# A decoder layer on 8 cores: the attention and FFN weights are cast to bf16 in DRAM earlier in the program, and loaded from there

## The chip, the cores and the metric

The kernel runs on the 8 cores of one Trainium2 chip. All cores run the same program on different tokens and do not exchange data. The metric is the device time in microseconds (us) of the slowest core.

## The reference

One layer of a decoder: x is (2, 8192, 1024), mem is (2, 256, 1024), all float32. Three sub-layers, each with an RMSNorm before it and an RMSNorm on its result before the residual addition:

1. Token mixing: one projection of 1024 to 2048 columns; half of it goes through a gated MLP with causal mixing in chunks of 128 tokens, half through a short convolution and a linear recurrence over the sequence; both are normed and go through one 1024x1024 projection (w_out).
2. Cross-attention: 4 heads of 256 into the 256 memory tokens, with w_q (1024x1024), w_kv (1024x2048) and w_o (1024x1024).
3. SwiGLU FFN: `(silu(h @ w_gate) * (h @ w_up)) @ w_down` with 2816 hidden columns.

```python
h = h + rms_norm(token_mixer(rms_norm(h, n_pre_mix), ...), n_post_mix)
h = h + rms_norm(mem_cross_attention(rms_norm(h, n_pre_x), rms_norm(mem, n_mem), w_q, w_kv, w_o), n_post_x)
h = h + rms_norm(swiglu(rms_norm(h, n_pre_ffn), w_gate, w_up, w_down), n_post_ffn)
```

All weights come as float32 in DRAM. The kernel multiplies in bf16.

## The kernel before, in words

Every core owns 2048 tokens. Since the recurrence runs over the whole sequence, a core also runs the recurrent branch over up to 6144 tokens that lie before its own. Tokens lie along the free axis, features on the partitions. Activations are float32 in DRAM and SBUF; what goes into a matmul is bf16. The program has four stages, one after the other:

- **The prefix stage** (`p_tile`, 12 tiles of 512 tokens, two buffer sets): load of x (2 MB, `load_x`, L560), norm, the recurrent branch's projection, convolution, gates and scan (L637). It needs one quarter of w_in (columns 1024 to 1535).
- **The mix stage** (`mix_tile`, 8 tiles of 256 tokens, three sets): load of x (1 MB a tile), the whole token mixer, the residual, a store to a DRAM tensor h1d (L789).
- **The attention stage** (`att_tile`, 8 tiles of 256 tokens, three sets): before its tiles, the norm of mem and the matmuls for K (kT) and V (vv); each tile loads from h1d (L829) and stores to h2d (L863).
- **The FFN stage** (8 tiles of 256 tokens): each tile loads from h2d (L917), runs 22 pairs of gate and up groups of 8 matmuls each, then the down projection with 22 matmuls a group, and stores outT (L954).

Between the stages all SBUF is given to other tensors. So there is a barrier (`kb.barrier`: bar1 at L695, bar_m at L796, bar2 at L870): the first writer of a buffer of the next stage waits for every instruction and transfer of the program before it. For that reason the weights of the attention stage (w_q, both halves of w_kv, w_o: 4.2 million elements) and those of the FFN (8.65 million) are loaded behind the barriers, at L799 to L802 and L900 to L911. These loads are issued from the POOL queue and cast float32 to bf16 on the way to SBUF. Loads of x, h1d, h2d and mem, and the stores, are issued from the SP queue and do not cast. The early weights (w_in in four parts, w_out) are loaded by casting transfers at the program's start.

Order. The program first lists operations with the buffers that they read and write. `KB.schedule` (L106) then plays them through with an estimated cost each, and fixes the order of instructions of every engine and queue: of the operations of an engine whose inputs are there, the one that can start first goes next, and between equals the one listed first. Transfers in this play do not share bandwidth. On the chip each engine runs its fixed list in order, and waits at each instruction for the semaphores of what it depends on. The generators of two or three tiles are interleaved by `run_pipelined` (L655), with a hook (`p_hook`) that is called when a new tile begins. So the instruction list of ScalarE (ACT) mixes tiles: the squares of a later tile's norm (L503) stand ahead of evacuations of an earlier tile's matmuls.

The weight tensors are single dependencies: a gate group waits for both halves of w_gate (`B_wg + B_xn_t`, L937), an up group for both halves of w_up. Each queue hands out semaphores in turn, 20 on SP and 12 on POOL; a transfer waits for the earlier one that had the same semaphore.

Of the kernel before, what the change touches and what calls it, by code (L numbers as in the profile page):

```python
# [7 lines left out]
BF16 = mybir.dt.bfloat16  # L8
# [5 lines left out]
D = 1024  # L14
# [7 lines left out]
DFF = 2816  # L22
# [268 lines left out]
def bufs(n, name):  # L291
    return [Buf(f"{name}{i}") for i in range(n)]


def build_program():
    nc = bass.Bass("TRN2", target_bir_lowering=False)

    def din(name, shape):
        return nc.dram_tensor(name, shape, F32, kind="ExternalInput").ap()
# [4 lines left out]
    w_q_d = din("w_q", [D, D])  # L304
    w_kv_d = din("w_kv", [D, 2048])
    w_o_d = din("w_o", [D, D])
    w_gate_d = din("w_gate", [D, DFF])
    w_up_d = din("w_up", [D, DFF])
    w_down_d = din("w_down", [DFF, D])
# [8 lines left out]
    outT = nc.dram_tensor("outT", [D, SEG], F32, kind="ExternalOutput").ap()  # L318
    h2d = nc.dram_tensor("h2d", [D, SEG], F32).ap()
    h1d = nc.dram_tensor("h1d", [D, SEG], F32).ap()  # L320

    with ExitStack() as st:
        TOTAL = 211968
# [3 lines left out]
        kb = KB(nc, st)  # L327
        pe, act, dve, pool, sp = kb.pe, kb.act, kb.dve, kb.pool, kb.sp
# [109 lines left out]
        w_q = ar.alloc([KC, D], BF16, "w_q")  # L438
        w_o = ar.alloc([KC, D], BF16, "w_o")
        kT = ar.alloc([8, 256], BF16)  # L440
        vv = ar.alloc([2, 1024], BF16)
        wkvK = ar.alloc([KC, D], BF16, "wkvK")
        wkvV = ar.alloc([KC, D], BF16, "wkvV")
# [3 lines left out]
        B_wq, B_wo, B_kT, B_vv, B_wkvK, B_wkvV = Buf("w_q"), Buf("w_o"), Buf("kT"), Buf("vv"), Buf("wkvK"), Buf("wkvV")  # L447
# [28 lines left out]
        def TT(eng, out, in0, in1, op, reads, writes):  # L476
            kb.op(eng, lambda e: e.tensor_tensor(out=out, in0=in0, in1=in1, op=op), reads, writes, cost=dcost(out), tag='tt')  # L477
# [57 lines left out]
        def wload(dst, src, wr, extra=()):  # L535
            kb.dma(pool, lambda e: e.dma_start(out=dst, in_=src.rearrange("(k p) c -> p k c", p=128)), writes=wr,  # L536
                   cost=3.0 + dst.free_size() * 128 * 4 / 250e3, extra_deps=extra)
# [117 lines left out]
        def run_pipelined(make_gen, n_tiles, lag, hook=None, k=2):  # L655
            gens, count, nxt = [], {}, 0
            while nxt < n_tiles or gens:
                if nxt < n_tiles and (len(gens) == 0 or (len(gens) < k and count[gens[-1][0]] >= lag)):
                    gens.append((nxt, make_gen(nxt)))
                    count[nxt] = 0  # L660
                    nxt += 1
                    if hook is not None:
                        hook(nxt)
                for tt, g in list(gens):
                    try:
                        next(g)
                        count[tt] += 1
                    except StopIteration:
                        gens.remove((tt, g))
# [15 lines left out]
        def p_hook(nxt):  # L685
            if nxt == 2:
                wload(w_in[:, :, 0:512], w_in_d[:, 0:512], [B_win[0]])
                wload(w_in[:, :, 512:1024], w_in_d[:, 512:1024], [B_win[1]])
                wload(w_in[:, :, 1536:2048], w_in_d[:, 1536:2048], [B_win[3]])
                wload(w_out, w_out_d, [B_wout])  # L690
                kb.dma(sp, lambda e: e.dma_start(out=lng, in_=lnrow_d[:, 0:512]), writes=[B_ln])
                kb.dma(sp, lambda e: e.dma_start(out=lnb, in_=lnrow_d[:, 512:1024]), writes=[B_ln])
        run_pipelined(p_tile, N_PRE, LAG_P, p_hook)

        bar1 = kb.barrier(sp)  # L695
        for b_ in M_bufs:
            b_.writer = bar1
        MB = MS[2]
        kb.dma(sp, lambda e: e.dma_start(out=MB.gv[:, 0, :], in_=wsT_d), writes=[MB.B_gv[0]])
        kb.dma(sp, lambda e: e.dma_start(out=MB.gv[:, 1, 0:128], in_=cmask_d), writes=[MB.B_gv[1]])  # L700
        for h in range(4):
            TT(dve, wsm[:, h, :], MB.gv[:, 0, h * 128:(h + 1) * 128], MB.gv[:, 1, 0:128], ALU.mult,
               [MB.B_gv[0], MB.B_gv[1]], [B_wsm])
        kb.dma(sp, lambda e: e.dma_start(out=MB.gu[0:1, 0:2, :].rearrange("p a b -> p (a b)"), in_=bsrow_d),
               writes=MB.B_gu[0:2])
        kb.op(dve, lambda e: e.tensor_copy(out=bsrow[0:1, :], in_=MB.gu[0:1, 0:2, :].rearrange("p a b -> p (a b)")),
# [89 lines left out]
        bar_m = kb.barrier(sp)  # L796
        for b_ in A_bufs:
            b_.writer = bar_m
        wload(w_q, w_q_d, [B_wq])  # L799
        wload(wkvK, w_kv_d[:, 0:1024], [B_wkvK])  # L800
        wload(wkvV, w_kv_d[:, 1024:2048], [B_wkvV])
        wload(w_o, w_o_d, [B_wo])  # L802
        kb.dma(sp, lambda e: e.dma_start(out=mt, in_=memT.rearrange("(k p) n -> p k n", p=128)), writes=B_mt)
        for _ in rms_stats(AS[2], lambda c: mt[:, c, :], B_mt, KC, ones1024, lambda c: msq[:, c, :], B_msq):
            pass
        r, rb = AS[2].last_r
# [67 lines left out]
        wg = ar.alloc([KC, DFF], BF16, "wg")  # L874
        wu = ar.alloc([KC, DFF], BF16, "wu")
        wd = ar.alloc([FC, D], BF16, "wd")
        B_wg, B_wu, B_wd = bufs(2, "wg"), bufs(2, "wu"), Buf("wd")
# [21 lines left out]

        half = DFF // 2  # L900
        for hf in range(2):
            kb.dma(pool, lambda e, hf=hf: e.dma_start(  # L902
                out=wg[:, :, hf * half:(hf + 1) * half],
                in_=w_gate_d[:, hf * half:(hf + 1) * half].rearrange("(k p) c -> p k c", p=128)),
                writes=[B_wg[hf]], cost=26.0)
            kb.dma(pool, lambda e, hf=hf: e.dma_start(
                out=wu[:, :, hf * half:(hf + 1) * half],
                in_=w_up_d[:, hf * half:(hf + 1) * half].rearrange("(k p) c -> p k c", p=128)),
                writes=[B_wu[hf]], cost=26.0)
        kb.dma(pool, lambda e: e.dma_start(out=wd, in_=w_down_d.rearrange("(k p) c -> p k c", p=128)), writes=[B_wd],  # L910
               cost=50.0)  # L911
        out_tokens = []
        NFT = SEG // NF

# [16 lines left out]
        for t in range(NFT):  # L931
# [19 lines left out]
            for _ in postnorm_res(FS, lambda oc: hh[:, oc, :], B_hh, lambda oc: fyg[:, oc, :], B_fyg,  # L951
# [3 lines left out]
                out=outT[:, t * NF:(t + 1) * NF].rearrange("(k p) n -> p k n", p=128), in_=hh), reads=B_hh, cost=8.0)  # L955
# [70 lines left out]
```

How the kernel before makes its waits and increments, by code:

```python
            def body(e_):  # L255
                for waits, o in plans[eng.name]:
                    for s, v in waits:
                        e_.wait_ge(s, v)
                    if o.fn is None:
                        continue
                    ins = o.fn(e_)
                    ins.then_inc(o.sem, 16 if o.is_dma else 1)
```

## Time and profile before

| | |
|---|---|
| time, median of 2 runs | 1895.65 us (1837.28 and 1954.03) |
| the profiled execution's own time | 1834.22 us |
| its span on the slowest core (core 6) | 1832.7 us |
| spans of the 8 cores | 1790.8 to 1832.7 us |
| busy: PE (matmul), PEld (weight load), DVE, ACT, POOL | 61%, 45%, 50%, 49%, 1% of the span |
| DMA moved, mean | 111.58 MB, 61 GB/s |

The profile is of one execution on its slowest core. PE is TensorE, DVE is VectorE, ACT is ScalarE, POOL is GpSimd, SP is SyncE; the letter q behind one (SPq) means its queue of DMA issues. A helper records most operations, so most instructions carry the helper's line: L461 is every matmul of a group, L470 every ACT operation, L477, L481, L484 and L488 the DVE ones. The name mem is the one SBUF tensor out of which all tiles are cut; ps is PSUM. The stages lie, on core 6, at 0 to 494 us (prefix), 494 to 921 (mix), 927 to 1232 (attention) and 1238 to 1833 (FFN). A row of a timeline has start, duration, engine, line, operation, output <- input, and in brackets how long the engine sat idle before it and what it waited for; neighbours of one form are merged (x11). Bytes of a casting transfer are counted as written, that is in bf16.

### The profile page before, as it was taken

What the parts mean: (1) busy time and instruction counts of PE and PEld (TensorE: products, weight loads), DVE (VectorE), ACT (ScalarE), POOL (GpSimd) and SP (SyncE); (2) the same over time, 40 slices, a digit from 0 to 9 for tenths busy, and PEclk for the clock granted to TensorE, in tenths of its full rate; (3) what the DMA queues carried; (4) which work ended last, traced back from release to release, by engine and by line L of the source; (5) the groups of instructions that cost most, each with busy time, mean ns of one, the idle gap of its engine ahead of it and who ended that gap; (6) DMA issues with size and microseconds to landing.
All of it is one profiled execution on the core that took longest, in us unless ns stands there. A gap on an engine that the chain in (4) does not pass through costs nothing.

```text
span 1832.7 us, 25333 instructions; the slowest of 8 cores (1790.8 to 1832.7 us)
## 1 busy us (share of the span) xinstructions
PE 1112.2 (61%) x8296; PEld 825.8 (45%) x8296; DVE 917.5 (50%) x1938; ACT 894.0 (49%) x2081; POOL 17.2 (1%) x24
## 2 busy tenths in 40 slices
PE   0525326235076568376505968650299999999996
PEld 0202102112053445154303756540188888888885
DVE  0488888888748857857611343430023213321321
ACT  0385685685466657667512646541024343433332
POOL 1000000000000000000000000001000000000000
PEclk9957667566577679588657989885599999999998
DMA  9703113120110040030087030219941101100100
GB/s 176 139 31 92 44 49 92 21 72 1 42 35 1 1 138 1 1 115 1 16 180 127 21 119 24 93 47 174 170 82 47 47 1 48 47 24 24 47 24 24
DMA packets 81075, 111.58 MB, mean 61 GB/s; under 512 B 1585, under 2 KB 55985, under 8 KB 80946
## 3 DMA queue, kind: packets, MB, share of 16 engines
q1 hardware_dynamic: 64594, 77.98, 14.9%
q0 software_dynamic: 16352, 31.98, 10.7%
q8 instruction: 68, 1.11, 0.3%
q14 instruction: 61, 0.50, 0.1%
HBM read 116.78 MB, written 25.17 MB: 77 GB/s over the span
## 4 chain that ended last, share of the span: by engine, by line
PE 43%; DVE 21%; ACT 15%; issue 8%; another core or an unknown queue 6%; DMA 5%; DVEq 1%; ACTq 0%; SPq 0%; POOL 0%; POOLq 0%
PE ps L461 42%; ACT mem L470 13%; DVE mem L488 9%; DVE mem L477 8%; DMA mem<-w_kv 2%; DMA mem<-xsT 2%; ACT L470 2%; DVE mem L484 2%; DVE mem L637 1%; DVEq L258 1%; DMA mem<-h2d 0%; DMA h2d<-mem 0%; DVE mem L481 0%; ACTq L258 0%
## 5 line engine op out<-in xcount | busy, mean ns | idle before, releaser
L461 PE MATMUL ps<-mem 128*128 128x256 bf16 (+1 forms) x8168 | 1090.4, 296 | 680.5 <-ACT mem L470 471.5
L461 PEld LDWEIGHTS ps<-mem 128*128 128x128 bf16 x8168 | 813.5, 101 | 954.0 <-issue 794.2
L488 DVE SCALAR_TENSOR_TENSOR mem<-mem 128x256 bf16<-128x256 f32 (+3 forms) x760 | 416.1, 586 | 300.6 <-ACT mem L470 273.5
L470 ACT ACTIVATE mem<-mem 128x256 bf16<-128x256 f32 (+5 forms) x887 | 378.8, 477 | 294.1 <-DMA mem<-xsT 79.2
L470 ACT ACTIVATE mem<-ps 128x256 f32<-128x256 f32 (+2 forms) x777 | 299.7, 402 | 394.5 <-PE ps L461 333.3
L477 DVE TENSOR_TENSOR mem<-mem 128x256 f32<-128x256 f32 (+2 forms) x580 | 236.5, 437 | 105.0 <-ACT mem L470 66.9
L477 DVE TENSOR_TENSOR mem<-mem,ps 128x256 bf16<-128x256 f32 (+1 forms) x208 | 84.9, 419 | 368.1 <-PE ps L461 339.9
L470 ACT ACTIVATE mem<-ps,mem 128x256 f32<-128x256 f32 (+1 forms) x352 | 173.7, 536 | 170.2 <-PE ps L461 158.3
L470 ACT ACT_TABLE_LOAD x65 | 83.4, 1283 | 68.2 <-PE ps L461 61.8
L637 DVE TENSOR_TENSOR_SCAN mem<-mem 128x512 f32<-128x512 f32 (+1 forms) x80 | 85.2, 1065 | 0.0
L477 DVE TENSOR_TENSOR mem<-ps,mem 128x256 bf16<-128x256 f32 x64 | 24.2, 420 | 81.1 <-ACT mem L470 75.6
L484 DVE TENSOR_SCALAR mem<-mem 128x512 f32<-128x512 f32 (+1 forms) x96 | 47.7, 497 | 14.8 <-ACT mem L470 14.8
L481 DVE TENSOR_SCALAR mem<-mem 128x512 f32<-128x512 f32 (+2 forms) x83 | 32.5, 392 | 11.5 <-DMA mem<-vecs 3.0
L769 PE MATMUL ps<-mem 128*128 128x128 bf16 x64 | 15.9, 248 | 26.1 <-DVE mem L477 18.0
L750 DVE BATCH_NORM_STATS2 mem<-mem 128x6 f32<-128x512 f32 x16 | 11.0, 690 | 23.5 <-ACT mem L470 22.9
L769 PEld LDWEIGHTS ps<-mem 128*128 128x128 bf16 x64 | 6.3, 98 | 32.4 <-issue 27.9
L771 PE MATMUL ps<-mem 1*128 1x128 bf16 x64 | 15.8, 246 | 0.0
L536 POOL DMA_DIRECT2D mem<-w_q x1 | 0.9, 881 | 917.2 <-DMA h1d<-mem 917.2
L771 PEld LDWEIGHTS ps<-mem 1*128 1x128 bf16 x64 | 6.0, 93 | 6.3 <-issue 1.4
L641 DVE COPY mem<-mem 128x1 f32<-128x1 f32 x32 | 4.9, 153 | 3.2
L902 POOL DMA_DIRECT2D mem<-w_gate x2 | 1.8, 890 | 308.1 <-DMA h2d<-mem 308.1
L536 POOL DMA_DIRECT2D mem<-w_in x4 | 3.6, 923 | 0.0
(19 smaller groups left out, 16.2 us busy)
## 6 DMA issues: line engine op xcount, KB each, us to landing
mem<-xsT SPq DMA_DIRECT2D x12, 2048.0 KB, 17.8
mem<-xsT SPq DMA_DIRECT2D x8, 1024.0 KB, 7.0
h1d<-mem SPq DMA_DIRECT2D x8, 1024.0 KB, 5.0
mem<-h1d SPq DMA_DIRECT2D x8, 1024.0 KB, 5.5
h2d<-mem SPq DMA_DIRECT2D x8, 1024.0 KB, 4.4
mem<-h2d SPq DMA_DIRECT2D x8, 1024.0 KB, 5.2
outT<-mem SPq DMA_DIRECT2D x8, 1024.0 KB, 4.2
mem<-w_gate POOLq DMA_DIRECT2D x2, 2816.0 KB, 47.6
```

What stands on the lines that cost most here:

```text
L258: e_.wait_ge(s, v)
L461: ins = e.matmul(out_ap, lhsT=l, rhs=r, start=(i == 0), stop=(i == n - 1))
L470: kb.op(act, lambda e: e.activation(out=out, in_=in_, func=func, **kw), reads, writes, cost=0.2 + out.free_size() * 0.00085, tag=nm, tset= ...
L477: kb.op(eng, lambda e: e.tensor_tensor(out=out, in0=in0, in1=in1, op=op), reads, writes, cost=dcost(out), tag='tt')
L481: kb.op(eng, lambda e: e.tensor_scalar(out=out, in0=in0, scalar1=s1, scalar2=None, op0=op0), reads, writes, cost=dcost(out, 0.7), tag='ts')
L484: kb.op(eng, lambda e: e.tensor_scalar(out=out, in0=in0, scalar1=s1, scalar2=s2, op0=op0, op1=op1), reads, writes, cost=dcost(out, 0.7), t ...
L488: kb.op(dve, lambda e: e.scalar_tensor_tensor(out=out, in0=in0, scalar=scalar, in1=in1, op0=op0, op1=op1), reads, writes, cost=dcost(out, ...
L637: kb.op(dve, lambda e, c=c: e.tensor_tensor_scan(out=S.hs[:, c, :], data0=S.ta4[c], data1=S.thi4[:, c, :], initial=state[:, c:c + 1], op0= ...
L641: kb.op(dve, lambda e, c=c: e.tensor_copy(out=state[:, c:c + 1], in_=S.hs[:, c, N - 1:N]), [S.B_hs[c]], [B_state[c]], cost=0.1)
L750: kb.op(dve, lambda e, n=n: e.bn_stats(out=stt[:, 6 * n:6 * n + 6], in_=S.gv[:, n, :]), [S.B_gv[n]], [B_stt])
L769: e.matmul(ps[:, n * 128:(n + 1) * 128], lhsT=S.vtm[:, n, h * 128:(h + 1) * 128], rhs=wsm[:, h, :], start=True, stop=False)
L771: ins = e.matmul(ps[:, n * 128:(n + 1) * 128], lhsT=ones1[0:1, :], rhs=bsrow[0:1, h * 128:(h + 1) * 128], start=False, stop=True)
```

## The change

Six bf16 tensors in DRAM are added. A helper `precast` issues from the POOL queue a DRAM to DRAM transfer that casts a weight into its bf16 tensor. Those of w_q, w_kv (two halves) and w_o are listed when the third prefix tile begins and depend on nothing. Those of w_gate, w_up (two halves each) and w_down are listed behind the first barrier and depend on it. A helper `bload` issues from the SP queue a plain bf16 load into SBUF; it takes the place of the nine casting loads behind the second and third barrier, depends on its own `precast`, and has another estimated cost. The half of w_kv for K is now loaded ahead of w_q.

```diff
--- before.py
+++ after.py
@@ -318,6 +318,12 @@
     outT = nc.dram_tensor("outT", [D, SEG], F32, kind="ExternalOutput").ap()
     h2d = nc.dram_tensor("h2d", [D, SEG], F32).ap()
     h1d = nc.dram_tensor("h1d", [D, SEG], F32).ap()
+    wq_b = nc.dram_tensor("wq_b", [D, D], BF16).ap()
+    wo_b = nc.dram_tensor("wo_b", [D, D], BF16).ap()
+    wkv_b = nc.dram_tensor("wkv_b", [D, 2048], BF16).ap()
+    wg_b = nc.dram_tensor("wg_b", [D, DFF], BF16).ap()
+    wu_b = nc.dram_tensor("wu_b", [D, DFF], BF16).ap()
+    wd_b = nc.dram_tensor("wd_b", [DFF, D], BF16).ap()
 
     with ExitStack() as st:
         TOTAL = 211968
@@ -690,11 +696,38 @@
                 wload(w_out, w_out_d, [B_wout])
                 kb.dma(sp, lambda e: e.dma_start(out=lng, in_=lnrow_d[:, 0:512]), writes=[B_ln])
                 kb.dma(sp, lambda e: e.dma_start(out=lnb, in_=lnrow_d[:, 512:1024]), writes=[B_ln])
+        B_pc = {n_: Buf("pc_" + n_) for n_ in ("wq", "wo", "wkv0", "wkv1", "wg0", "wg1", "wu0", "wu1", "wd")}
+
+        def precast(dst, src_, b, extra=()):
+            n_el = src_.shape[0] * src_.shape[1]
+            kb.dma(pool, lambda e: e.dma_start(out=dst.rearrange("(k p) c -> p k c", p=128),
+                                               in_=src_.rearrange("(k p) c -> p k c", p=128)),
+                   writes=[b], cost=4.0 + n_el * 6 / 200e3, extra_deps=extra)
+
+        def bload(dst, src_, rb, wr, extra=()):
+            n_el = src_.shape[0] * src_.shape[1]
+            kb.dma(sp, lambda e: e.dma_start(out=dst, in_=src_.rearrange("(k p) c -> p k c", p=128)),
+                   reads=rb, writes=wr, cost=3.0 + n_el * 2 / 300e3, extra_deps=extra)
+
+        _p_hook0 = p_hook
+
+        def p_hook(nxt):
+            _p_hook0(nxt)
+            if nxt == 3:
+                precast(wq_b, w_q_d, B_pc["wq"])
+                precast(wkv_b[:, 0:1024], w_kv_d[:, 0:1024], B_pc["wkv0"])
+                precast(wkv_b[:, 1024:2048], w_kv_d[:, 1024:2048], B_pc["wkv1"])
+                precast(wo_b, w_o_d, B_pc["wo"])
         run_pipelined(p_tile, N_PRE, LAG_P, p_hook)
 
         bar1 = kb.barrier(sp)
         for b_ in M_bufs:
             b_.writer = bar1
+        hfc = DFF // 2
+        for hf_ in range(2):
+            precast(wg_b[:, hf_ * hfc:(hf_ + 1) * hfc], w_gate_d[:, hf_ * hfc:(hf_ + 1) * hfc], B_pc["wg%d" % hf_], [bar1])
+            precast(wu_b[:, hf_ * hfc:(hf_ + 1) * hfc], w_up_d[:, hf_ * hfc:(hf_ + 1) * hfc], B_pc["wu%d" % hf_], [bar1])
+        precast(wd_b, w_down_d, B_pc["wd"], [bar1])
         MB = MS[2]
         kb.dma(sp, lambda e: e.dma_start(out=MB.gv[:, 0, :], in_=wsT_d), writes=[MB.B_gv[0]])
         kb.dma(sp, lambda e: e.dma_start(out=MB.gv[:, 1, 0:128], in_=cmask_d), writes=[MB.B_gv[1]])
@@ -796,10 +829,10 @@
         bar_m = kb.barrier(sp)
         for b_ in A_bufs:
             b_.writer = bar_m
-        wload(w_q, w_q_d, [B_wq])
-        wload(wkvK, w_kv_d[:, 0:1024], [B_wkvK])
-        wload(wkvV, w_kv_d[:, 1024:2048], [B_wkvV])
-        wload(w_o, w_o_d, [B_wo])
+        bload(wkvK, wkv_b[:, 0:1024], [B_pc["wkv0"]], [B_wkvK])
+        bload(w_q, wq_b, [B_pc["wq"]], [B_wq])
+        bload(wkvV, wkv_b[:, 1024:2048], [B_pc["wkv1"]], [B_wkvV])
+        bload(w_o, wo_b, [B_pc["wo"]], [B_wo])
         kb.dma(sp, lambda e: e.dma_start(out=mt, in_=memT.rearrange("(k p) n -> p k n", p=128)), writes=B_mt)
         for _ in rms_stats(AS[2], lambda c: mt[:, c, :], B_mt, KC, ones1024, lambda c: msq[:, c, :], B_msq):
             pass
@@ -899,16 +932,9 @@
 
         half = DFF // 2
         for hf in range(2):
-            kb.dma(pool, lambda e, hf=hf: e.dma_start(
-                out=wg[:, :, hf * half:(hf + 1) * half],
-                in_=w_gate_d[:, hf * half:(hf + 1) * half].rearrange("(k p) c -> p k c", p=128)),
-                writes=[B_wg[hf]], cost=26.0)
-            kb.dma(pool, lambda e, hf=hf: e.dma_start(
-                out=wu[:, :, hf * half:(hf + 1) * half],
-                in_=w_up_d[:, hf * half:(hf + 1) * half].rearrange("(k p) c -> p k c", p=128)),
-                writes=[B_wu[hf]], cost=26.0)
-        kb.dma(pool, lambda e: e.dma_start(out=wd, in_=w_down_d.rearrange("(k p) c -> p k c", p=128)), writes=[B_wd],
-               cost=50.0)
+            bload(wg[:, :, hf * half:(hf + 1) * half], wg_b[:, hf * half:(hf + 1) * half], [B_pc["wg%d" % hf]], [B_wg[hf]])
+            bload(wu[:, :, hf * half:(hf + 1) * half], wu_b[:, hf * half:(hf + 1) * half], [B_pc["wu%d" % hf]], [B_wu[hf]])
+        bload(wd, wd_b, [B_pc["wd"]], [B_wd])
         out_tokens = []
         NFT = SEG // NF
 
```

## Rows read from the trace of the kernel before

**Rows 1.** Busy by stretch: PE, PEld, DVE, ACT, POOL; PEclk, DMA share, GB/s.
```profile
1232.00:1321.00 89.00, 3.73 (x16) 2.07 (x16) 3.50 (x9) 7.58 (x20) 4.85 (x5) 0.50 0.99 174
```
**Rows 2.** Chain that ended last: start, length, what.
```profile
494.09 13.02 DMA mem<-xsT
...
928.04 42.36 DMA mem<-w_kv
...
1251.58 53.49 another core or an unknown queue
```
**Rows 3.** Timeline, start of the FFN stage.
```profile
1238.26 0.98 SPq L917 DMA_DIRECT2D mem<-h2d  x2
...
1247.02 2.56 ACT L470 ACTIVATE mem<-mem 128x256 bf16<-128x256 f32 x8 [21.89 <-DMA mem<-h2d]
...
1253.43 3.26 DVE L488 SCALAR_TENSOR_TENSOR mem<-mem 128x256 bf16<-128x256 f32 x8 [21.19 <-ACT mem L470]
...
1321.07 40.76 PE L461 MATMUL ps<-mem 128*128 128x256 bf16 x352 [13.80 <-DMA mem<-w_up]
```
**Rows 4.** Timeline, start of the attention stage.
```profile
927.05 17.43 SPq L829 DMA_DIRECT2D mem<-h1d  x3
...
948.94 5.00 ACT L470 ACTIVATE mem<-mem 128x256 bf16<-128x256 f32 x16 [34.59 <-DMA mem<-h1d]
...
956.88 3.26 DVE L488 SCALAR_TENSOR_TENSOR mem<-mem 128x256 bf16<-128x256 f32 x8 [35.42 <-ACT mem L470]
...
970.53 8.81 PE L461 MATMUL ps<-mem 128*128 128x256 bf16 x64 [15.51 <-DMA mem<-w_kv]
...
984.95 1.64 ACT L470 ACTIVATE mem<-mem 128x256 bf16<-128x256 f32 x5 [14.39 <-DMA mem<-h1d]
...
987.72 10.45 PE L461 MATMUL ps<-mem 128*128 128x512 bf16 x48 [8.37 <-DMA mem<-w_kv]
...
1002.06 1.22 PE L461 MATMUL ps<-mem 128*128 128x256 bf16 x5 [3.90 <-DVE mem L488]
```
**Rows 5.** DMA by queue, 1266 to 1305 us: packets, MB, share of 16 engines.
```profile
q0 software_dynamic: 2375, 6.58, 105.5%
```
**Rows 6.** HBM traffic of the whole span, from the page.
```profile
HBM read 116.78 MB, written 25.17 MB: 77 GB/s over the span
```
**Rows 7.** DMA by queue, 148 to 169 us.
```profile
q1 hardware_dynamic: 2080, 4.19, 76.7%
```
**Rows 8.** DMA rate in 40 slices of 646 to 653 us.
```profile
GB/s 0 0 0 0 0 0 0 94 205 135 94 82 129 217 199 234 269 322 217 164 181 205 222 222 275 263 234 281 328 351 369 386 392 392 375 380 398 386 386 374
```
**Rows 9.** Timeline, start of the mix stage.
```profile
507.96 3.47 ACT L470 ACTIVATE mem<-mem 128x256 bf16<-128x256 f32 x11 [25.72 <-DMA mem<-xsT]
...
517.63 1.95 ACT L470 ACTIVATE mem<-mem 128x256 f32<-128x256 f32 x6
...
517.97 36.79 PE L461 MATMUL ps<-mem 128*128 128x256 bf16 x280 [0.91 <-DVE mem L488]
...
521.21 0.81 ACT L470 ACTIVATE mem<-ps 128x256 f32<-128x256 f32 x2
```
**Rows 10.** DMA by queue, 949 to 968 us.
```profile
q0 software_dynamic: 1217, 2.45, 79.7%
q1 hardware_dynamic: 1215, 1.23, 27.0%
```
**Rows 11.** DMA by queue, 494 to 501 us.
```profile
q1 hardware_dynamic: 1082, 1.12, 77.1%
```
**Rows 12.** DMA by queue, 1238 to 1247 us.
```profile
q0 software_dynamic: 79, 0.22, 13.0%
```
**Rows 13.** Timeline, prefix stage: loads of x, first squares, a later norm's matmuls.
```profile
57.45 5.30 ACT L470 ACTIVATE mem<-mem 128x512 bf16<-128x512 f32 x10 [25.85 <-DMA mem<-xsT]
...
74.99 3.69 SPq L560 DMA_DIRECT2D mem<-xsT  x2
...
132.30 3.57 PE L461 MATMUL ps<-mem 128*128 128x512 bf16 x8 [26.28 <-ACT mem L470]
```

## The prediction, written before the changed kernel was built

> **What bounds the kernel now.** First the busy time by stretch [rows 1]. No engine is busy over the whole span, so I looked for stretches in which none is: from 1232 to 1321 PE works 3.7 of 89 us and the DMA share is 0.99. The FFN's weights are being loaded. Next the chain of waits [rows 2]: three of its longest pieces are transfers at the heads of stages: x at 494, w_kv at 928, the FFN weights at 1251 (the chain calls them unknown; the timeline names them). Then the timelines of these heads. FFN [rows 3]: the first tile's input is there at 1247, its norm is done at 1253.43 + 3.26 = 1256.7, and the matmuls run densely only from 1321, behind w_up. Attention [rows 4]: PE works from 970.5, behind w_kv, and the stage's steady work begins at 1002. So some 83 and 75 us of stage heads are load time, and a load that is shorter gains there. Last the DMA counts, for its price.
>
> **The loads behind the barriers.** Casting loads move 6.58 MB of bf16 in 39 us, 169 GB/s, with all DMA engines busy [rows 5]. They read twice that: the 116.78 MB read [rows 6] are the float32 inputs plus h1d and h2d; so 337 GB/s are read. A plain bf16 load reads what it writes. Its rate is in no row; I bound it: 200 GB/s, all cores loading x at once in 2 KB rows 32 KB apart (4.19 MB in 21 us) [rows 7], and 392 GB/s, the plateau with SP's queue alone [rows 8]. I take 337, the rate at which all cores read these same weights.
>
> What is late next is on the same queue. SP issues in list order, and the weights are listed first: mem and the three h1d tiles stand behind 8.39 MB of weights, h2d behind all 17.30 MB, w_down too. Before, they went ahead of or beside POOL's transfers. SP's transfers landed in order: the first h1d tile let its squares start at 949, the third at 985 [rows 4]. I expect the same here.
>
> - **FFN.** Barrier 1238.3, start-up 1.5, 17.30/0.337 = 51.3, h2d 1.05 MB 3.1: the tile lands at 1294.2. From landing to the norm's end took 1256.7 - 1247.0 = 9.7, so dense matmuls from 1303.9, not 1321.1; less 0.9 for the one gate group that PE had done before. **-16 us** (at 392 GB/s -24, at 200 +21). The Trainium skill ("HBM Reference", Specifications) gives a core about 358 GB/s when both cores of a pair stream; by that estimate the load takes 48.3 us and the term is -19.
> - **Attention.** Start 927.6, weights 8.39/0.337 = 24.9, mem 3.1, first h1d tile 3.1: 958.7. From landing to xn took 956.88 + 3.26 - 948.94 = 11.2, then 64 matmuls for kT 8.8 and the stretch with vv 10.5 [rows 4]; now no weight is waited for in between: 989.2 for 1002.1. **-13 us** (392: -17, 200: +8). K before w_q and the planner's other costs may exchange kT with a tile's q: PE has both to do, 0.
> - Issue: nine issues leave POOL and nine come to SP; POOL's nine precasts cost an idle queue about 1 us each. SP may block while its queue is full, as for h1d (17.4 us for three) [rows 4]; behind it stand only the activation loads already counted. 0.
>
> **The casts in DRAM.** They run beside computation, so they cost where they delay a load that is waited for.
>
> - **Mix stage.** The five FFN casts wait for the first barrier, as do the three x loads on the chain at 494. The DMA engines serve both queues packet by packet: 1217 packets of POOL's queue against 1215 of SP's in 19 us [rows 10], though POOL's are twice as large or more; SP got 1.23 MB in 19 us, 65 GB/s. A packet of the FFN weights holds an engine for 16 x 39/2375 = 0.26 us [rows 5], a pair of packets in the attention's head 16 x 19/1216 = 0.25; scaling the weight's part to the larger row (0.19 for 2 KB, 0.06 left for SP's 1 KB) gives 0.32 a pair: 51 GB/s for x. POOL's queue starts slowly (79 packets in its first 9 us [rows 12]), so by 502 SP has moved about 1.2 MB of the 3.48 (three tiles and small tensors; 1.12 from 494 to 501 before [rows 11]); the other 2.28 need 45 us: the third tile lands at 547, not about 513. That matters, because ACT runs its list in order: the squares of tiles 2 and 3 stand before the first evacuation of tile 1, at 521.2 [rows 9]. It moves to 547 + 3.9 (8 squares of 0.32, a table load) = 551, 30 later. PE can meanwhile fill about six PSUM banks, 48 of its 280 matmuls at 0.131 = 6 us. **+25 us**, and nothing in the stage gives it back, for the tiles behind reuse these buffers. Bounds: at 65 GB/s +14; if the cast's packets take 1.5 times as long, 36 GB/s and +42; 0 if POOL starts so late that x is through.
> - Later loads of this stage (from 641) are free of it: 17.3 MB at 169 GB/s beside x end by about 615.
> - **Prefix stage.** The attention's casts follow w_out in POOL's queue, from about 66 to 165 us. The first x pair shared the DMA engines with w_in and landed 54 us after its issue [rows 13]. At that rate the pair issued at 75 lands at 129; its second norm's squares run from about 129 to 134 (matmuls of the first norm at 132.3). **0** by that row; with packets 1.5 times as long +27. No gain is possible, these loads are not waited for.
>
> **Sum.** 0 + 25 - 13 - 16 = -4: 1834.2 - 4 = **1830 us**, against the profiled execution's own 1834.22 us (span 1832.7 and 1.5 around it). That is 3 us below the lower of the two runs shown and 61 below their median; these lie 6% apart, so I count from the profiled one.
>
> **The rivals.**
>
> 1. *x is not delayed.* POOL's casts start late, or give way. For it: the slow start [rows 12]; 1.12 MB of x in the first 7 us [rows 11]. Against: the third h1d tile landed 58 us after the barrier. Time: 1834 - 29 = 1805; with loads at 392 GB/s 1834 - 41 = 1793.
> 2. *Slower: the cast is a transfer with two HBM sides.* Written bf16 goes to HBM too, 6 bytes an element for 4, so a packet holds its engine 1.5 times as long and x waits longer: mix +42, prefix +27, with the gains 1834 + 42 + 27 - 29 = 1874. It decides in favour of slower once the x packets get under about 40 GB/s at 494 and the pair at 75 lands after 134. For it: reads alone keep the engines full [rows 5]. Against: the engines read and write at once. The skill's page of HBM has the 358 GB/s as the domain's share for all traffic; by it the FFN casts would take 8.65 x 6/358 = 145 us as an estimate, against 102 by rows 5. No run so far has a DRAM to DRAM transfer.
> 3. *The plain loads run at 200 GB/s* and the activations behind them come late: 25 + 8 + 21 = +54, 1888. For it rows 7; against: those rows are 32 KB apart, the new ones follow each other.
> 4. *The load does not become shorter*: a packet costs by its number, not by the bytes read, 169 GB/s stays: attention +17, FFN +38, mix +25: 1914. Against: 392 in rows 8 with 1 KB packets.
>
> **Chances.** Forecast 0.50 (its own range 1815 to 1852), rival 1 0.22, rival 2 0.15, rival 3 0.09, rival 4 0.04. Two per cent is 37 us, about what a measurement of this kernel can tell from no change. Faster than 1797: a third of rival 1 and a little of the forecast, 0.10. Slower than 1871: half of rival 2, most of 3, all of 4 and 0.02 for what I did not see, 0.20. Within: 0.70. The range takes rival 1 to its middle and rivals 2 and 3 nearly whole: 1796 to 1888.
>
> **What would show it.** HBM read 142 MB and written 51 (25.7 more of each). At the mix stage's start: the third x tile 50 us after the barrier, and the first evacuation of tile 1 at about 551. At the attention's start ACT idle until about 32 us after the barrier, for h1d behind the weights, then PE without a gap; at the FFN's, dense matmuls 66 us after the barrier and not 83, with h2d the last to land. Wrong would make it: x landing as before (rival 1), bload rates far from 337, or h2d landing before w_down.

## The result: 6% slower, and the profile after

The changed kernel took 1951.93 us (median of 11 runs, 1937.5 to 2063.56). Ratio to the kernel before, with the interval: 1.0619 (1.0585 to 1.0652). The medians themselves (before: 1860.74 over the runs beside it) stand a little closer, because some runs on both sides were disturbed and the ratio leaves these out. The profiled execution's span is 1950.6 us on core 6, the core that was slowest before too, so the two traces compare core by core. The forecast, 1830 with a range of 1796 to 1888, was wrong.

By stage on core 6, read from the first transfer behind each barrier: prefix 492.9 to 524.9 (+32), mix 433.8 to 553.8 (+120), attention 311.6 to 300.7 (-11), FFN 594.4 to 571.2 (-23). Sum +118, the difference of the spans. So the loads behind the barriers did become shorter, and the casts cost several times what these gave.

The chain of waits of the changed kernel (start, length, what) has four long unnamed pieces:

```profile
131.05 28.25 another core or an unknown queue
...
513.66 70.60 another core or an unknown queue
...
587.90 28.14 another core or an unknown queue
619.46 52.44 another core or an unknown queue
```

The timeline names them. First the mix stage's head, which answers to [rows 9], whose barrier lay at 492.9 and lies at 524.9 here:

```profile
526.11 46.25 SPq L566 DMA_DIRECT2D mem<-xsT  x3
...
585.34 2.56 ACT L476 ACTIVATE mem<-mem 128x256 bf16<-128x256 f32 x8 [71.68 <-issue]
...
616.12 1.03 ACT L476 ACTIVATE mem<-mem 128x256 bf16<-128x256 f32 x3 [28.23 <-DMA mem<-xsT]
...
671.98 1.03 ACT L476 ACTIVATE mem<-mem 128x256 bf16<-128x256 f32 x3 [52.52 <-DMA mem<-xsT]
...
676.62 2.04 ACT L476 ACTIVATE mem<-ps 128x256 f32<-128x256 f32 x7
```

The three x tiles land about 60, 91 and 147 us behind the barrier. The last line is the first evacuation, at 151.7 behind the barrier; before it was at 28.4. PE had filled seven banks and waited, and ACT evacuates the seven in a row.

Who held the DMA engines is in the DMA counts by queue (packets, MB, share of 16 engines). From 534 to 585 us:

```profile
q0 software_dynamic: 1713, 4.77, 68.8%
q1 hardware_dynamic: 1707, 1.73, 27.3%
```

and from 616 to 672 us:

```profile
q0 software_dynamic: 2470, 5.88, 91.2%
q1 hardware_dynamic: 390, 0.39, 6.9%
```

Packet for packet, as in [rows 10], but x moves at 1.73 MB / 51 us = 34 GB/s. And in the second stretch the last 390 packets of x take 56 us.

The prefix stage, against [rows 13]: the pair of x tiles issued at 77 keeps ACT waiting 28 us, until 159. (A pair later in the stage is not awaited.)

```profile
77.01 3.69 SPq L566 DMA_DIRECT2D mem<-xsT  x2
...
159.39 5.30 ACT L476 ACTIVATE mem<-mem 128x512 bf16<-128x512 f32 x10 [28.33 <-DMA mem<-xsT]
```

The two later heads, against [rows 3, 4] (barriers at 1078.7 and 1379.4), and the DMA count of 1380 to 1427:

```profile
1110.27 5.01 ACT L476 ACTIVATE mem<-mem 128x256 bf16<-128x256 f32 x16 [43.52 <-DMA mem<-h1d]
...
1122.07 17.82 PE L467 MATMUL ps<-mem 128*128 128x256 bf16 x112 [5.71 <-DVE mem L494]
1143.62 12.24 PE L467 MATMUL ps<-mem 128*128 128x256 bf16 x96 [3.73 <-DVE mem L494]
...
1428.09 2.56 ACT L476 ACTIVATE mem<-mem 128x256 bf16<-128x256 f32 x8 [60.68 <-DMA mem<-h2d]
...
1438.12 7.12 PE L467 MATMUL ps<-mem 128*128 128x256 bf16 x39 [5.46 <-DVE mem L494]
```
```profile
DMA packets 8245, 18.57 MB, mean 395 GB/s; under 512 B 96, under 2 KB 1333, under 8 KB 8245
```

Both times the activation lands last, behind the weights, as forecast, and PE then waits for no weight any more. Dense FFN matmuls start 58.7 us behind the barrier (82.8 before). HBM traffic, against [rows 6], rose by 25.7 MB each way:

```profile
HBM read 142.47 MB, written 50.86 MB: 99 GB/s over the span
```

### The profile page after: what moved, and what is told of

Read it like the earlier page. It is cut to its first block, busy times and chain, and to the rows that moved or that the text cites. A ratio compares the mean times of both kernels' runs of the same rounds, so it can differ in the third digit from the quotient of the medians.

```text
span 1950.6 us, 25346 instructions; the slowest of 8 cores (1905.8 to 1950.6 us)
## 1 busy us (share of the span) xinstructions
PE 1115.8 (57%) x8296; PEld 827.1 (42%) x8296; DVE 917.7 (47%) x1938; ACT 894.9 (46%) x2081; POOL 17.2 (1%) x24
## 4 chain that ended last, share of the span: by engine, by line
PE 41%; DVE 18%; ACT 16%; another core or an unknown queue 11%; issue 8%; DMA 4%; SPq 2%; DVEq 1%; ACTq 0%
PE ps L467 40%; ACT mem L476 13%; DVE mem L494 9%; DVE mem L483 7%; ACT L476 2%; SPq L709 2%; DMA mem<-h2d 1%; DVE mem L490 1%; DMA mem<-xsT 1%; DMA mem<-h1d 1%; DVE mem L643 1%; DVEq L258 1%; ACTq L258 0%; SPq L836 0%
## 5 line engine op out<-in xcount | busy, mean ns | idle before, releaser
L802 PE MATMUL ps<-mem 128*128 128x128 bf16 x64 | 15.9, 248 | 25.7 <-DVE mem L483 17.6
L802 PEld LDWEIGHTS ps<-mem 128*128 128x128 bf16 x64 | 6.3, 99 | 32.0 <-issue 27.5
```

The source lines that it names most:

```text
L802: e.matmul(ps[:, n * 128:(n + 1) * 128], lhsT=S.vtm[:, n, h * 128:(h + 1) * 128], rhs=wsm[:, h, :], start=True, stop=False)
```

## The experiments

Stage times of every run below are medians over the 8 cores, read on each core from the first transfer behind each barrier, in the one profiled execution of each kernel. Where an edit leaves a stage alone, its median still differs between runs: 481 to 491 for the prefix stage, 427 to 430 (mix), 306 to 310 (attention) and 590 to 592 (FFN). "x" is the longest of the mix stage's first three x loads, from issue to landing. The last two are the kernel before with the edit shown, all others the changed kernel.

| kernel | prefix | mix | x | attention | FFN | ratio to before (95% interval) |
|---|---|---|---|---|---|---|
| before | 483 | 427 | 15 | 308 | 592 | |
| changed | 521 | 527 | 115 | 303 | 577 | 1.062 (1.059 to 1.065) |
| attention part only | 520 | 429 | 15 | 305 | 592 | 1.013 (1.005 to 1.021) |
| FFN part only | 491 | 520 | 110 | 306 | 580 | 1.040 (1.037 to 1.043) |
| FFN casts after x | 515 | 457 | 14 | 304 | 580 | 1.021 (1.018 to 1.024) |
| small cast packets | 520 | 473 | 56 | 302 | 577 | 1.029 (1.019 to 1.039) |
| half-read copies | 517 | 522 | 111 | 306 | 590 | 1.066 (1.060 to 1.072) |
| casts in gaps only | 494 | 430 | 17 | 306 | 581 | 0.993 (0.991 to 0.995) |
| casts in gaps, activations first | 490 | 432 | 17 | 279 | 535 | 0.953 (0.948 to 0.959) |
| the same and late w_in | 471 | 430 | 16 | 277 | 535 | 0.941 (0.938 to 0.945) |
| before, half dependencies | 481 | 430 | 16 | 307 | 583 | 0.996 (0.994 to 0.999) |
| before, half dependencies, late w_in | 472 | 430 | 16 | 310 | 585 | 0.985 (0.983 to 0.987) |

The theory: the whole loss is x loads that share the DMA engines with casts, and x waits one cast packet for each packet of its own. Rivals: the casts cost time wherever they lie, or x is slowed by bytes and not by packets.

**Each half alone.**

```diff
-        for hf_ in range(2):          # no FFN casts; FFN weights loaded from float32 as before
-            precast(wg_b[...], w_gate_d[...], B_pc["wg%d" % hf_], [bar1])
...
```

> Only the attention's weights are cast early and loaded as bf16; the FFN's weights are loaded as before the change. Theory (the whole loss comes from x loads that share the DMA engines with the casts): the prefix stage stays 32 us longer (barrier at about 525 us), the mix stage is as before (434 us from barrier to barrier), the attention stage 11 us shorter, the FFN stage as before: 1834 + 32 - 11 = 1855 us. Rival (the two parts hinder each other, for example by DRAM traffic that lasts): the stages do not add up, and the mix stage is more than 10 us longer though no cast runs in it.

Measured 1856.8 us, as expected: the prefix stage keeps its loss, the mix stage is as before. The other half (no attention casts):

> Only the FFN's weights are cast early and loaded as bf16; the attention's weights are loaded as before the change. Theory: prefix stage as before (barrier at 493), third x tile of the mix stage about 147 us behind the barrier, that stage 120 us longer, attention as before, FFN stage 23 us shorter: 1834 + 120 - 23 = 1931 us. Rival (the delay at the head of the mix stage needs the attention's casts too): third x tile under 100 us behind the barrier, under 1890 us.

Measured 1906.44 us, less than expected. The 147 us that I had put there were those of the changed kernel's slowest core; its median over cores is 115, and this run's is 110. So the delay at the mix stage's head needs no attention cast. The parts' excesses (24 and 73 us over the 1833 us measured beside them) stay some 20 short of the whole's, which these few runs do not resolve further.

**FFN casts behind x.**

```diff
+        def m_hook(nxt):              # called when the fourth mix tile begins
+            if nxt == 4:
+                ... precast(..., [XL[2]])   # XL: the ids of the x loads; all five casts
```

> As the changed kernel, but the five FFN casts wait until the third x tile of the mix stage has landed, instead of the first barrier alone. Theory (the 120 us are the wait for these three tiles): the third tile lands about 20 us behind the barrier, the first evacuation of a gelu 29 us behind it, and the time falls by 110 to 127 us to 1825 to 1840; if the casts, 140 to 170 us long, then meet the second trio of stores and loads some 150 us behind the barrier, up to 30 more. Rival (the casts cost the mix stage wherever they lie in it, through DRAM or SBUF contention): mix stage still over 500 us, time over 1900.

Measured 1870.69 us, mix 457. The head's 100 us are gone (x lands in 14 us), and a new wait of 29 appears where it was named as possible: the casts are still running when the first tiles are stored. SP's queue on the slowest core:

```profile
669.29 0.37 SPq L820 DMA_DIRECT2D h1d<-mem  x1
696.82 0.37 SPq L566 DMA_DIRECT2D mem<-xsT  x1
```

The store took 27.5 us, where 5 were usual, and the load of the next x tile waits for it. The run also shows the cast by itself. From 560 to 640 us nothing else moves:

```profile
q0 software_dynamic: 3142, 8.71, 101.2%
```

A packet takes 16 x 80/3142 = 0.407 us in the mean. The same rows of the same weights cast to SBUF took 0.263 [rows 5]. So a cast to DRAM costs 1.55 times a cast to SBUF; it writes 109 GB/s of bf16. Not every packet became longer: by the times of the single packets in the trace, the commonest is 0.229 us in both, but 30% of them took over 0.5 us here, and 7% in the stretch of [rows 5]. In the changed kernel's pair of 0.476 us, x's packets became longer too: by the shares of the two queues from 534 to 585 us, 0.33 us is the cast's and 0.13 is x's, which was 0.07 in [rows 10].

Read and written together, 6 bytes an element, the 109 GB/s of bf16 are 327 GB/s of HBM traffic. The Trainium skill ("HBM Reference", Specifications) gives a core effectively about 358 GB/s of its HBM's bandwidth; the measured 327 lie a little under that.

**Smaller packets.**

```diff
-            precast(wg_b[:, half], w_gate_d[:, half], ...)
+            for c0_ in range(lo_, hi_, 352):    # 512 for w_down
+                precast(dst_[:, c0_:c0_ + 352], src_[:, c0_:c0_ + 352], b_, [bar1])
```

> As the changed kernel, but the FFN casts go in pieces of 352 columns (w_down 512), so that a packet of the cast reads 1408 or 2048 bytes instead of 5632 or 4096; the bytes, the queue and the time of issue are the same. Theory A (the DMA engines take one packet from each queue in turn, so x waits for one cast packet per packet of its own): with 0.476 us a pair now, of which about 0.12 is x's own, a pair takes 0.2 to 0.25 us, the third x tile lands 45 to 75 us behind the barrier instead of 147, and the time falls to 1860 to 1885 us. Theory B (x is slow because the casts fill the HBM or the engines by bytes): the bytes are the same, the third tile lands 130 to 160 us behind the barrier, and the time stays within 20 us of 1950.

Measured 1886.25 us, x 56. Theory A holds for the division between the queues: the same bytes from the same queue, issued at the same point, and x takes half as long. On the slowest core, 531 to 571 us:

```profile
q0 software_dynamic: 4478, 3.10, 62.9%
q1 hardware_dynamic: 2606, 2.62, 41.5%
```

One packet of x in 16 x 40/2606 = 0.246 us, 66 GB/s. The turns are not strictly one to one any more: 1.7 small cast packets for each of x.

**Copies that read half.**

```diff
-    wg_b = nc.dram_tensor("wg_b", [D, DFF], BF16).ap()
+    wg_b = nc.dram_tensor("wg_c", [D, DFF // 2], F32).ap()   # scratch; copies of 704 float32 columns
```

> As the changed kernel at the mix stage's head, but the five FFN casts are plain float32 copies of half the columns into scratch that nothing reads: each packet reads 2816 bytes instead of 5632 and writes the same 2816 bytes to DRAM; the FFN weights are loaded as before the change. Theory R (a cast packet is long because of what it reads): a pair of packets takes about 0.30 us instead of 0.476, the third x tile lands 55 to 80 us behind the barrier (median of cores 115 in the changed kernel). Theory W (it is long because it writes to DRAM): the third tile lands 100 us or more behind it.

Measured 1955.77 us, x 111: by the letter theory W, but the run is inconclusive. Core 6, 527 to 567 us:

```profile
q0 software_dynamic: 1110, 6.07, 67.8%
q1 hardware_dynamic: 1107, 1.12, 25.6%
```

A copy's packet carries 6.07 MB/1110 = 5.5 KB, not 2.8: two rows went in one packet. So the bytes read per packet had not changed, those written had doubled, and a pair took 0.578 us. The run can't tell theory R from theory W.

One count fits all of these stretches: bytes of HBM traffic, read and written alike. A core moved 2 x 6.58 MB in 39 us, 337 GB/s, in [rows 5]; by the same sum it moved 323 GB/s in [rows 10], (3 x 4.77 + 1.73)/51 = 315 at the mix stage's head of the changed kernel, 327 with the cast alone, 298 with the small packets, and 331 with the copies. So the bytes go far to set the total, as theory B had it, and the turns by packet divide it: x had 11% of the total beside the large cast packets and 22% beside the small ones. Whether HBM or the DMA engines set this total, no run here separates.

**Casts where nothing is awaited.**

```diff
+            if nxt == 5: precast(wq_b, w_q_d, B_pc["wq"], [PL[3]])   # PL: x loads of the prefix stage
...                                     # nxt 7, 9, 11: K half, V half, w_o behind PL[5], PL[7], PL[9]
+            if nxt == 7: precast(wd_b, w_down_d, B_pc["wd"], [XL[5]])   # the other FFN casts behind XL[2]
```

> The change with nothing but the casts placed elsewhere: one attention cast behind every second pair of x tiles, four FFN casts behind the mix stage's third x tile, w_down's behind its sixth. Order on SP's queue and dependencies as in the change. Theory (placement alone was the loss, the gain behind the barriers is as measured): medians over the cores of 490 (prefix), 432 (mix), 303 (attention), 578 (FFN), against 483, 427, 308 and 592 before: the time 1834 - 7 = 1820 to 1830 us. Rival (the changed kernel's later stages are shorter only because the cores had drifted apart): attention and FFN as before, and over 1840.

Measured 1818.45 us: mix 430, prefix 494. Placement alone turns +6.2% into -0.7%. Of the gain behind the barriers, the FFN's 10 us stand out by these medians (15 in the changed kernel); the attention's 2 do not, and the prefix stage's 494 is hardly above the 481 to 491 that it takes without casts. Next the order on SP's queue, with the groups' dependencies:

```diff
+        # SP's loads, in words: mem, K half, h1d tile 0, V half, w_q, h1d tile 1, w_o, h1d tile 2
+        f_load(0, 4.6); f_load(1, 7.2)          # both h2d tiles ahead of the FFN weights
-                         B_wg + B_xn_t, [pbg])
+                         [B_wg[f // 11]] + B_xn_t, [pbg])                      # B_wu alike
```

> All of the change kept, but each cast placed where no load is awaited: one attention cast behind every second pair of x tiles of the prefix stage, four FFN casts behind the mix stage's third x tile, w_down's behind its sixth; on SP's queue the activations go ahead of the weights they are needed with (mem, K half, first h1d tile, V half, w_q, and so on; both h2d tiles ahead of the FFN weights); a gate or up group waits for its own half of the weight only. Theory (the loss lay in x loads behind casts, and half of the gain in activations behind weights): prefix stage 0 to 5 us longer than before, mix stage within 10 us of 427, attention 40 shorter than before, FFN 62 shorter, so 1740 us (1720 to 1770). Rival (casts beside computation cost time wherever they lie): prefix and mix stage together over 40 us longer, time over 1780.

Measured 1750.58 us. The prefix stage is 7 longer, mix 4, attention 30 shorter (40 expected), FFN 56 shorter (62 expected). What the order and the dependencies gave each was not run apart here. PE at the FFN's head on the slowest core, whose h2d loads were issued at 1207.6:

```profile
1230.04 7.32 PE L467 MATMUL ps<-mem 128*128 128x256 bf16 x48 [8.94 <-DMA mem<-wg_b]
1238.24 15.88 PE L467 MATMUL ps<-mem 128*128 128x256 bf16 x144 [0.89 <-DMA mem<-wu_b]
```

Dense from 30.6 us behind the barrier, with 2.9 us of a later gap. Then the program's own start, where casting loads lie ahead of x too:

```diff
-            if nxt == 2:
-                wload(w_in[:, :, 0:512], w_in_d[:, 0:512], [B_win[0]])        # two more parts, w_out
+            if nxt == 3:
+                wload(w_in[:, :, 0:512], w_in_d[:, 0:512], [B_win[0]], [PL[1]])
```

> As the run with casts in the gaps, and also the three parts of w_in that the prefix stage doesn't use, and w_out, are issued behind the second x tile of the prefix stage instead of at the start. Theory (any casting load ahead of an awaited x tile delays it the same way): the second x tile lands 20 to 25 us after the start instead of 57, the prefix stage is 25 to 37 us shorter than in that run, the rest the same: about 1705 us. Rival (the start is bound by the needed quarter of w_in, or by HBM): less than 15 us shorter.

Measured 1728.44 us, the fastest version here, 5.9% under the kernel before. The prefix stage is 19 us shorter than in the run ahead of it, between theory and rival. ACT of the slowest core:

```profile
29.01 2.71 ACT L476 ACTIVATE mem<-mem 128x512 bf16<-128x512 f32 x5 [21.36 <-DMA mem<-xsT]
38.84 5.30 ACT L476 ACTIVATE mem<-mem 128x512 bf16<-128x512 f32 x10 [7.12 <-DMA mem<-xsT]
```

The second tile comes at 39 instead of 57, not at 20 to 25: the first one still takes 26 us beside the needed quarter of w_in.

**What needs no cast in DRAM.** The kernel before with the half dependency alone, and with late w_in:

> The kernel before the change, without any cast in DRAM, only that a gate or up group waits for its own half of the weight. Dense matmuls then start when the first halves land, 47 us behind the last barrier (1285.8 on core 6) instead of 83, and wait again for the second half of w_up (landed at 1321) and for w_down (1352): 10 to 20 us shorter, 1814 to 1824 us. If it is more, the casts in DRAM are worth less than the theory says.

> The kernel before without any cast in DRAM, with the two edits that need none: a gate or up group waits for its own half, and w_in's three other parts and w_out are issued behind the second x tile. Theory: the half dependency gave 6 us, the late w_in about 20 (as in the run with both): 1800 to 1812 us. Then casts in DRAM, well placed, are worth 70 to 85 us more (1728 measured with them). Rival (they are worth little once x is free): under 1770.

Measured 1825.82 and 1805.22 us. The half dependency alone gives less than expected: PE starts at 1286 on the slowest core and then waits 12.3 us for the second half of w_up and 9.2 for w_down:

```profile
1285.96 22.22 PE L461 MATMUL ps<-mem 128*128 128x256 bf16 x184 [15.82 <-DMA mem<-w_up]
1320.52 20.27 PE L461 MATMUL ps<-mem 128*128 128x256 bf16 x168 [12.33 <-DMA mem<-w_up]
1350.02 32.49 PE L461 MATMUL ps<-mem 128*128 128x256 bf16 x272 [9.24 <-DMA mem<-w_down]
```

With well-placed casts in DRAM and the activations ahead the same two edits end at 1728, 77 us lower.

## Why the prediction was wrong

**The terms behind the barriers held within their bounds.** Attention: forecast -13; on core 6 K and V are through and q begins 64.9 us behind the barrier instead of 75.4, -10.5, and the stage is 11 shorter (5 by the medians of the table). FFN: forecast -16; on core 6 the dense matmuls start 24 earlier and the stage is 23 shorter (15 by the medians). The order was as foreseen, h1d and h2d last. The rate was taken as 337 GB/s and was 395 on core 6, where my upper end (392) gave -24; the cores lie between 323 and 414 (last section), so that the middle came out right owes something to luck.

**The term that failed is the mix stage's: +25, bounds 0 to +42; measured +120 on core 6, 100 in the median.** The mechanism was the forecast one: equal turns by packet, the third tile, ACT's list in order. On core 6 the tile landed 147 us behind the barrier and not 54 (the prediction's 547 less 493; its list of signs says 50), in three shares:

- The cast's packet. I took 0.32 us a pair, scaling a cast to SBUF with the bytes read, and left out what this cast writes to HBM. It was 0.476. 3.14 MB at 34 and not 51 GB/s: 92 us for 62, +31. By bytes read and written my own rows had the price: a pair carries 4 + 1 KB of HBM traffic in [rows 10] and 5.5 + 2.75 + 1 here, 1.85 times as much, and 1.85 times the 0.25 us there is 0.46. The prediction had this as rival 2 (36 GB/s), with 0.15.
- The start. I let x move 1.2 MB before POOL's queue got going, by the slow start in [rows 12]. From 524 to 534 us it moved 0.34 MB: +17. This was no bound of mine at all; I carried a rate from one stage to another.

```profile
q0 software_dynamic: 184, 0.52, 55.4%
q1 hardware_dynamic: 300, 0.34, 14.2%
```

- The tail. At 34 GB/s x would have been through at 626; it was at 672, +46. From 616 on 390 packets of x were left; in equal turns on 16 engines that is 390/16 x 0.476 = 12 us, and it took 56. So the rest did not lie evenly. The trace marks each landing in 16 parts: of the third tile's, the first came at 613.4, the eighth at 625.5, the twelfth at 640.4, the fifteenth at 653.4 and the last at 671.9. The mean rate gives the middle part, and ACT waits for the last. Over the eight cores 22 to 46 us lie between the eighth part and the last, and at most 4 before the change. The prefix stage had shown this before the change: 4.03 of some 5 MB of SP's queue had moved by 30 us, and the second tile landed at 57. Why some parts lag stays open.

54 + 31 + 17 + 46 = 148. The casts themselves ended at 713 us and not by about 615; no load met them there, since the stage's first store had moved to 794.

**The prefix term, 0, upper bound +27: measured +32 on core 6.** I priced the pair by the first pair's 54 us. Its second tile landed 79 us after issue; 1.5 times 54 is 81. The bound was the value, and 2 to 3 us came at the very start.

**Where I chose wrongly.** For the unknown price I took the nearest row, one with another destination, and gave the other end 0.15, though a reason for it stood there: reads alone kept the engines full [rows 5]. Both cast terms hung on that choice, and so did the range: rival 2 would have said 1874. The start and the tail, in no bound, took it to 1950. That placement carries the loss is shown: the change with only the casts moved is 0.7% faster than before.

## What to carry to other kernels

A background transfer on another queue is free only where no load is awaited: its packets take turns with those of the awaited load, so look at the size of a packet on both sides, count the bytes that it reads and writes in HBM, and let the background issue depend on the landing of what is awaited. When a load is moved to another queue, see what now stands behind it: here the stages behind the barriers gained 12 us with the activations behind the weights, and 86 with them ahead and with groups that wait for their own half. Price a shared load by its slowest part and not by the mean rate.

## What the runs showed of the hardware that I had not expected

The same FFN load runs at different rates on different cores, and the rates go with how far apart two neighbours start. Each core's time is counted from its own start, so this supposes that neighbours start together, which is not shown. The first 35 us of it, from 3 us after its issue, in the changed kernel, core 6 (issue at 1379.4; core 7's at 1334.5) and core 4 (1357.7; core 5's at 1350.6):

```profile
DMA packets 5595, 14.38 MB, mean 411 GB/s; under 512 B 64, under 2 KB 64, under 8 KB 5595
```
```profile
DMA packets 4075, 11.30 MB, mean 323 GB/s; under 512 B 55, under 2 KB 55, under 8 KB 4075
```

Core 7 had 411 too, core 5 345; cores 0 and 1, 34 us apart, had 414 and 371, cores 2 and 3, 17 apart, 324 and 368. With only the casts moved to the gaps, where neighbours start 7 to 15 us apart, the rates are 323 to 361. The Trainium skill ("HBM Reference", Specifications) says that a core alone on its pair's HBM streams at about 425 GB/s and at about 358 when both do. The 411 and 414 lie a little under the first figure, the 323 to 361 around and under the second. So part of the changed kernel's gain behind the barriers probably came from its own delays, which had pushed the cores apart: the FFN stage is 15 us shorter in its median, and 10 with the casts in the gaps. No run moves the neighbours alone, so this stays argued.
